# High parts of the FFN weights on ScalarE, and the block sums of the down weights in other buffers, shared between GpSimd and VectorE

### What is the reference?

```python
def conv_ffn(xn, w_up, conv_w, conv_b, w_down):
    u = xn @ w_up
    s = u.shape[1]
    up = jnp.pad(u, ((0, 0), (CONV_WIDTH - 1, 0), (0, 0)))
    c = conv_b
    for j in range(CONV_WIDTH):
        c = c + conv_w[j] * up[:, j:j + s]
    val, gate = jnp.split(c, 2, axis=-1)
    return (jax.nn.silu(gate) * val) @ w_down
```

### What was edited?

ScalarE makes the high part of the up weights, but for the first three slots of each layer's FFN, and of the weights for products 1, 5 and 2; GpSimd makes their low parts as the high ones come. Quarter 12 is loaded earlier, ahead of the last two units' up weights, into the third buffer. The sums get other buffers: GpSimd makes 12 - 11 in the chain buffer (ahead of its work for product 1) and 22 - 12 in the third buffer. VectorE makes the other two: the second, (22 - 12) + 11, ahead of the taps of a part's last unit, and the fourth, that minus 21, between the low parts of products 6 and 7. Product 6 now uses the second sum where it had 22 - (12 - 11), which is the same. Quarter 21 is loaded into the chain buffer once the low part of product 5 is done. In ScalarE's order of work the high part of a weight slot stands between the bias step and the SiLU of a unit.

The diff, cut to its core:

```diff
@@ -54,6 +54,7 @@
 C_COLS = C_CONV + 2 * 176
 
 RAW, SPLIT, SLOT, PIECE = 2, 3, 2048, 512
+THIRD, CHAIN = RAW, RAW + 1
 
 
 class Signal:
@@ -88,58 +89,72 @@
...
 
     def nth(self, slot):
 
-        return sum(self.by_pool[:slot + 1])
+        return sum(self.lo_by_pool[:slot + 1])
 
     def fetch(self, slot, buffer, kk, nn, pieces):
 
-        self.arrived[buffer] += 16 * (len(pieces) if buffer < RAW else kk)
+        self.arrived[buffer] += 16 * (kk if buffer == THIRD else len(pieces))
         self.raws.append((slot, buffer, kk, nn, pieces, self.free[buffer]))
         return self.arrived[buffer]
 
-    def add(self, kk, nn, pieces):
+    def take_slot(self, kk, nn, r, need, lo_by_pool, hi_by_act):
+
+        n = len(self.slots)
+        self.slots.append((kk, nn, r, need))
+        self.lo_by_pool.append(int(lo_by_pool))
+        self.hi_by_pool.append(int(not hi_by_act))
+        if hi_by_act:
+            self.highs[n] = self.acts
+            self.acts += kk * nn // PIECE
+
+    def add(self, kk, nn, pieces, hi_by_act=False):
 
         n, r = len(self.slots), self.turn
         need = self.fetch(n, r, kk, nn, pieces)
-        self.slots.append((kk, nn, r, need))
-        self.by_pool.append(1)
+        self.take_slot(kk, nn, r, need, True, hi_by_act)
         self.free[r] = [(self.split_done, self.nth(n))]
         self.turn = 1 - r
 
-    def add_group(self, kk, quarters):
+    def add_first_quarter(self, kk, quarter):
+
+        return self.fetch(len(self.slots), THIRD, kk, 512, [(0, quarter)])
+
+    def add_group(self, kk, quarters, arrived_12):
 
         g = Group(self, len(self.slots), kk, self.turn)
-        g.arrived = {}
+        g.arrived = {"12": arrived_12}
         g.arrived["11"] = self.fetch(g.first, g.a, kk, 512, [(0, quarters["11"])])
-        g.arrived["12"] = self.fetch(g.first + 1, g.b, kk, 512, [(0, quarters["12"])])
-        g.arrived["22"] = self.fetch(g.first + 3, RAW, kk, 512, [(0, quarters["22"])])
-        self.slots += [(kk, 512, None, None)] * 7
-        self.by_pool += [1, 1, 1, 0, 0, 0, 0]
-        self.free[g.a] = [(self.split_done, self.nth(g.slot("1"))), (self.combined, g.sums + kk)]
-        g.arrived["21"] = self.fetch(g.first + 2, g.a, kk, 512, [(0, quarters["21"])])
-        self.free[g.a] = [(self.split_done, self.nth(g.slot("2"))), (self.combined, g.sums + 4 * kk)]
-        self.free[g.b] = [(self.lo_by_dve, g.lows + 2)]
-        self.free[RAW] = [(self.lo_by_dve, g.lows + 3)]
-        self.combinations, self.acts, self.dves = g.sums + 4 * kk, g.highs + 4 * kk, g.lows + 4
-        self.turn = g.b
+        g.arrived["22"] = self.fetch(g.first + 1, g.b, kk, 512, [(0, quarters["22"])])
+        for m in Group.ORDER:
+            self.take_slot(kk, 512, None, None, m in Group.SPLIT_BY_POOL, True)
+        self.free[CHAIN] = [(self.split_done, self.nth(g.slot("5")))]
+        g.arrived["21"] = self.fetch(g.first + 2, CHAIN, kk, 512, [(0, quarters["21"])])
+        self.free[g.a] = [(self.lo_by_dve, g.lows + 1), (self.summed, g.sums + 2 * kk)]
+        self.free[THIRD] = [(self.lo_by_dve, g.lows + 2)]
+        self.free[g.b] = [(self.lo_by_dve, g.lows + 3)]
+        self.combinations, self.sums, self.dves = g.combined + 2 * kk, g.sums + 2 * kk, g.lows + 4
+        self.turn = g.a
         self.groups[g.first] = g
         return g
 
@@ -152,13 +167,33 @@
...
+
+    def high(self, act, n):
+
+        kk, nn, r, need = self.slots[n]
+        size = kk * nn
+        act.wait_ge(self.used, n - SPLIT + 1)
+        act.wait_ge(self.loaded[r], need)
+        for c in range(0, size, PIECE):
+            act.activation(self.hi[:, n % SPLIT, c:c + PIECE], self.raw[:, r, c:c + PIECE], ACT.Copy).then_inc(self.hi_by_act, 1)
+
+    def low(self, pool, n, raw):
+
+        kk, nn, _, _ = self.slots[n]
+        hi, lo = self.hi[:, n % SPLIT, :], self.lo[:, n % SPLIT, :]
+        for i in range(kk * nn // PIECE):
+            c = slice(i * PIECE, (i + 1) * PIECE)
+            pool.wait_ge(self.hi_by_act, self.highs[n] + i + 1)
+            ins = pool.tensor_tensor(lo[:, c], raw[:, c], hi[:, c].bitcast(F32), ALU.subtract)
+        ins.then_inc(self.split_done, 1)
 
     def halve(self, pool, n, raw):
 
@@ -201,8 +236,11 @@
                 n += 7
                 continue
             kk, nn, r, need = self.slots[n]
-            pool.wait_ge(self.loaded[r], need)
-            self.halve(pool, n, self.raw[:, r, 0:kk * nn])
+            if n in self.highs:
+                self.low(pool, n, self.raw[:, r, :])
+            else:
+                pool.wait_ge(self.loaded[r], need)
+                self.halve(pool, n, self.raw[:, r, 0:kk * nn])
             n += 1
         self.cut = n
@@ -218,66 +256,78 @@
 
 
     ORDER = ("1", "5", "2", "6", "7", "3", "4")
+    SPLIT_BY_POOL = ("1", "5", "2")
     LATE = ("6", "7", "3", "4")
 
     def __init__(self, weights, first, kk, a):
         self.W, self.first, self.kk, self.a, self.b = weights, first, kk, a, 1 - a
-        self.sums, self.highs, self.lows = weights.combinations, weights.acts, weights.dves
+        self.combined, self.sums, self.lows = weights.combinations, weights.sums, weights.dves
 
     def slot(self, m):
         return self.first + self.ORDER.index(m)
 
     def quarter(self, buffer, k):
-        return self.W.third[k] if buffer == RAW else self.W.raw[:, buffer, k * 512:k * 512 + 512]
-
-    def chain(self, k):
-        return self.W.chain[:, k * 512:k * 512 + 512]
+        if buffer == THIRD:
+            return self.W.third[k]
+        whole = self.W.chain if buffer == CHAIN else self.W.raw[:, buffer, :]
+        return whole[:, k * 512:k * 512 + 512]
+
+    def source(self, m, k):
+        return self.quarter({"1": self.a, "6": self.a, "7": THIRD, "3": self.b}.get(m, CHAIN), k)
 
     def gpsimd(self, pool):
 
         W, kk = self.W, self.kk
+        pool.wait_ge(W.loaded[THIRD], self.arrived["12"])
         pool.wait_ge(W.loaded[self.a], self.arrived["11"])
-        W.halve(pool, self.slot("1"), W.raw[:, self.a, 0:kk * 512])
-        pool.wait_ge(W.loaded[self.b], self.arrived["12"])
         if self.lows:
             pool.wait_ge(W.lo_by_dve, self.lows)
         for k in range(kk):
-            pool.tensor_tensor(self.chain(k), self.quarter(self.b, k), self.quarter(self.a, k), ALU.subtract).then_inc(W.combined, 1)
-        pool.wait_ge(W.combined, self.sums + kk)
-        W.halve(pool, self.slot("5"), W.chain[:, 0:kk * 512])
-        pool.wait_ge(W.loaded[self.a], self.arrived["21"])
-        W.halve(pool, self.slot("2"), W.raw[:, self.a, 0:kk * 512])
-        pool.wait_ge(W.loaded[RAW], self.arrived["22"])
-        pool.wait_ge(W.split_done, W.nth(self.slot("5")))
+            pool.tensor_tensor(self.quarter(CHAIN, k), self.quarter(THIRD, k), self.quarter(self.a, k), ALU.subtract).then_inc(W.combined, 1)
+        W.low(pool, self.slot("1"), W.raw[:, self.a, :])
+        pool.wait_ge(W.loaded[self.b], self.arrived["22"])
         for k in range(kk):
-            pool.tensor_tensor(self.chain(k), self.quarter(RAW, k), self.chain(k), ALU.subtract).then_inc(W.combined, 1)
+            pool.tensor_tensor(self.quarter(THIRD, k), self.quarter(self.b, k), self.quarter(THIRD, k), ALU.subtract).then_inc(W.combined, 1)
+        W.low(pool, self.slot("5"), W.chain)
+        W.low(pool, self.slot("2"), W.chain)
+
+    def second_sum(self, dve):
+
+        W = self.W
+        dve.wait_ge(W.split_done, W.nth(self.slot("1")))
+        for k in range(self.kk):
+            dve.wait_ge(W.combined, self.combined + self.kk + k + 1)
+            a = self.quarter(self.a, k)
+            dve.tensor_tensor(a, self.quarter(THIRD, k), a, ALU.add).then_inc(W.summed, 1)
+
+    def fourth_sum(self, dve):
+
+        W = self.W
+        dve.wait_ge(W.split_done, W.nth(self.slot("2")))
+        dve.wait_ge(W.summed, self.sums + self.kk)
+        for k in range(self.kk):
+            chain = self.quarter(CHAIN, k)
+            dve.tensor_tensor(chain, self.quarter(self.a, k), chain, ALU.subtract).then_inc(W.summed, 1)
+
+    def high(self, act, m):
+
+        W, n, kk = self.W, self.slot(m), self.kk
+        act.wait_ge(W.used, n - SPLIT + 1)
+        if m in "12":
+            act.wait_ge(*{"1": (W.loaded[self.a], self.arrived["11"]), "2": (W.loaded[CHAIN], self.arrived["21"])}[m])
         for k in range(kk):
-            pool.tensor_tensor(self.quarter(self.b, k), self.quarter(RAW, k), self.quarter(self.b, k), ALU.subtract).then_inc(W.combined, 1)
-        pool.wait_ge(W.lo_by_dve, self.lows + 1)
-        for k in range(kk):
-            pool.wait_ge(W.combined, self.sums + kk + k + 1)
-            pool.tensor_tensor(self.chain(k), self.chain(k), self.quarter(self.a, k), ALU.subtract).then_inc(W.combined, 1)
-
-    def source(self, m, k):
-        return self.quarter({"7": self.b, "3": RAW}[m], k) if m in "73" else self.chain(k)
-
-    def high(self, act, m):
-
-        W, n, i = self.W, self.slot(m), self.LATE.index(m)
```

(85 more changed lines are left out.)

### Where does the old version spend its time?

How to read it: one execution, slowest core, us unless ns; L and a number is a source line. 1 busy time by engine, 2 the same in 40 slices (tenths; PEclk the granted TensorE clock), 3 DMA queues, 4 the chain that set the end, 5 groups by cost and what they waited for, 6 DMA issues and landing times.

```text
span 1778.3 us, 25085 instructions
## 1 busy us (share of the span) xinstructions
PE 1716.6 (97%) x9548; PEld 1387.6 (78%) x9548; DVE 1136.7 (64%) x2133; ACT 642.4 (36%) x1388; POOL 1114.0 (63%) x1090
## 2 busy tenths in 40 slices
PE   9999999999999999999989989899999998998996
PEld 7876787797699777788768768697777986886784
DVE  6997734875633555437766765857773579369468
ACT  4636423214413444323212222356563333123124
POOL 8534556553185634358977978685344688879773
PEclk9999999999999999999999999999999999999998
DMA  6322223222332311133233224142212240430521
GB/s 189 106 70 101 67 79 94 71 84 50 109 101 81 118 48 48 48 88 102 72 95 103 86 75 121 51 133 72 72 48 72 72 131 31 135 119 24 141 73 48
DMA packets 174600, 152.46 MB, mean 86 GB/s; under 512 B 5720, under 2 KB 149464, under 8 KB 174480
## 3 DMA queue, kind: packets, MB, share of 16 engines
q1 hardware_dynamic: 172304, 148.32, 27.3%
q10 hardware_dynamic: 2176, 2.53, 0.4%
HBM read 147.65 MB, written 2.14 MB: 84 GB/s over the span
## 4 chain that ended last, share of the span: by engine, by line
PE 80%; DVE 15%; ACT 3%; issue 1%; DMA 0%; POOL 0%; SPq 0%; DVEq 0%; ACTq 0%
PE ps L428 65%; DVE w_lo L281 2%; DVE ffn_a_lo L2838 2%; DVE ffn_cv L2817 2%; PE ps L2363 2%; PE ps L2398 2%; PE ps L2383 2%; DVE h L2684 2%; DVE ffn_cv L2831 1%; PE ps L1830 1%; PE ps L499 1%; PE ps L1808 1%; ACT ffn_cv L2777 1%; DVE ffn_cv L2853 1%; DVE ffn_cv L2855 1%
## 5 line engine op out<-in xcount | busy, mean ns | idle before, releaser
L188 POOL TENSOR_SCALAR w_hi<-w_raw 128x512 fp32r<-128x512 f32 x468 | 289.3, 644 | 605.1 <-PE ps L428 605.1
L192 POOL TENSOR_TENSOR w_lo<-w_raw,w_hi 128x512 fp32r<-128x512 f32 x468 | 624.1, 1365 | 10.1
L428 PE MATMUL ps<-x_hi,w_hi 128*128 128x512 f32 (+2 forms) x1432 | 532.4, 372 | 0.8 <-DVE x_lo L700 0.4
L428 PE MATMUL ps<-x_hi,w_lo 128*128 128x512 f32 (+2 forms) x1432 | 522.5, 365 | 0.0
L428 PE MATMUL ps<-x_lo,w_hi 128*128 128x512 f32 (+2 forms) x1432 | 522.0, 365 | 0.0
L428 PEld LDWEIGHTS ps<-x_hi,w_hi 128*128 128x128 f32 (+1 forms) x1432 | 269.3, 188 | 60.8 <-issue 16.5
L428 PEld LDWEIGHTS ps<-x_hi,w_lo 128*128 128x128 f32 (+1 forms) x1432 | 269.3, 188 | 44.1
L428 PEld LDWEIGHTS ps<-x_lo,w_hi 128*128 128x128 f32 (+1 forms) x1432 | 269.6, 188 | 40.1
L2817 DVE SCALAR_TENSOR_TENSOR ffn_cv<-ps,col,ffn_cv 128x510 f32<-128x510 f32 (+1 forms) x176 | 131.8, 749 | 139.6 <-ACT ffn_cv L2777 134.9
L428 PE MATMUL ps<-w_hi,ffn_a_hi 128*128 128x512 f32 x308 | 128.5, 417 | 43.2 <-DVE ffn_a_lo L2838 29.0
L2777 ACT ACTIVATE ffn_cv<-ps,col 128x512 f32<-128x512 f32 x88 | 63.5, 772 | 193.0 <-PE ps L428 193.0
(11 more groups left out here) (394 smaller groups left out, 2864.8 us busy)
## 6 DMA issues: line engine op xcount, KB each, us to landing
w_raw<-w_up SPq DMA_DIRECT2D x88, 512.0 KB, 5.2
w_raw<-od_w_in SPq DMA_DIRECT2D x12, 1024.0 KB, 5.1
w_raw<-w_down SPq DMA_DIRECT2D x12, 1024.0 KB, 4.9
w_raw<-w_in_fox SPq DMA_DIRECT2D x10, 1024.0 KB, 5.4
w_raw<-w_in_dil SPq DMA_DIRECT2D x10, 1024.0 KB, 5.2
w_raw<-w_out SPq DMA_DIRECT2D x8, 1024.0 KB, 5.1
w_raw<-ev_w_in SPq DMA_DIRECT2D x6, 1024.0 KB, 5.6
w_third<-w_down SPq DMA_DIRECT2D x18, 256.0 KB, 5.3
```

The costliest lines, as they stand in the source:

```text
L188: ins = pool.tensor_scalar(hi[:, c:min(c + PIECE, size)], raw[:, c:min(c + PIECE, size)], 1.0, 1.0, ALU.mult, ALU.mult)
L192: ins = pool.tensor_tensor(lo[:, c:min(c + PIECE, size)], raw[:, c:min(c + PIECE, size)], hi[:, c:min(c + PIECE, size)].bitcast(F32), ALU. ...
L428: mm = pe.matmul(o, l, r, start=start and i == 0, stop=stop and i == 2, skip_group_check=again)
```

### What were the times without the change?

| what | before |
|---|---|
| time, median of 3 runs | 1778.32 us (1776.79 to 1780.09) |
| the profiled execution's own time | 1780.11 us |
| its span in the profile | 1778.3 us |
| TensorE (PE) busy | 1716.6 us, 97% |
| VectorE (DVE) busy | 1136.7 us, 64% |
| GpSimd (POOL) busy | 1114.0 us, 63% |
| ScalarE (ACT) busy | 642.4 us, 36% |
| mean granted clock of TensorE | 0.986 |

### Did it help?

Run time went down by 2.6%.

The changed kernel takes 1733.10 us (median of 4 runs, 1732.28 to 1733.84) against 1779.09 us (median of 4 runs, 1776.79 to 1780.09). The ratio is 0.9743, 95% interval 0.9726 to 0.9760: 46 us, or 2.6%, faster. The forecast was 1761 us with a range of 1750 to 1777, so the direction was right and the size was not.

What follows compares the result with a forecast made beforehand. TensorE bounds most of the span, VectorE, slowed by GpSimd, the part ends: 9.6 us saved less 5 to 6.5 paid, net 3 to 4.5 a part, 16 to 22 over six; 1761 us, eight in ten 1750 to 1777.

Steps and rivals of the forecast that it cites:

- Where the time is open to gain: TensorE's idle time before the first down-product matmul: 43.2 us, 29.0 behind VectorE's activation lows, about 7.2 us a part.
- What VectorE saves: Part with four k blocks: 3.2 us at activation lows, 2.2 at each of two weight lows, 2 at small sums; 9.6 us.
- GpSimd's silence: At each part's end, GpSimd, relieved of three high splits and two block sums, should fall silent some 10 us sooner.
- without a pause: Before the change, GpSimd is at the third split and block sums without a pause while VectorE is the chain.
- What VectorE pays: Two block sums VectorE does itself, 2.5 us each undisturbed, up to 5.6 us otherwise: 5 to 6.5 us a part.
- net of 3 to 4.5: Gain in us per part, somewhat less with three k blocks; 16 to 22 us over six parts, less a little.
- The way to a slower kernel: Quarter 21's late-loaded ScalarE high part and early block sum delay last activations 5 us beyond the return: about 1790 us; slower: 0.10.

### Why was the prediction right in its mechanism and too small?

**Main cause of the outcome.** A part end is the stretch from the bias step of a part's last unit to that of the next part's first unit. In it the down product is done as seven block products, in the order 1, 5, 2, 6, 7, 3, 4. Up to the first matmul of product 7 VectorE sets the pace there, and GpSimd's work beside it made its sums of two SBUF operands 1.9 to 3.4 times as long. The change makes GpSimd silent 9.6 us after the last unit's bias step, where its last block sum used to end 29.1 us after it. What shows the cause is a run of the changed kernel with six idle 128x512 sums for GpSimd at the very last part end, which nothing reads or waits for: that part end went from 42.5 to 48.7 us, and it had taken 48.2 us before the change. For the other five part ends the same is read from their traces, and from a run with narrow idle sums in the second layer alone, which lengthened its two part ends with four blocks from 51.7 to 56.3 us.

**Where the time is open to gain: right.** The forecast named TensorE's 43.2 us of idle time ahead of the down products, 7.2 us a part. 31.0 us of it went.

**What VectorE saves: right.** Forecast 9.6 us a part with four blocks; measured in the first part of the second FFN 10.0 us: 3.3 at the activation lows (5.1 to 1.8 us, start to next start), 2.2 and 2.4 at the weight lows of products 6 and 7, 2.2 at the four small sums (5.6 to 3.4 us). GpSimd's silence itself was mis-sized: it came 19.5 us sooner, where the forecast had some 10. It also took GpSimd's splits and sums of before to run without a pause; there was one of 1.8 us ahead of the fourth sum, which alters none of these terms.

**What VectorE pays: mis-sized, and the step that failed.** Forecast 5 to 6.5 us for the two block sums that it took over; measured 3.0. The fourth sum takes 2.4 us, as a sum that nothing disturbs was forecast to. The second one also takes 2.4 us, but delays the path by 0.6 us alone. VectorE comes to this point 0.3 us before the last bias step begins and would have to wait for that step's first result; the taps start 2.07 us after the bias step begins, where they started 1.46 us after it before the change. GpSimd is idle just then, so nothing slows the sum either. The outcome is in the start of TensorE's first matmul of product 7, here in the first part of the second FFN, the kernel before first, then the changed one:

```profile
1509.78 0.47 PE L428 MATMUL ps<-w_hi,ffn_a_hi 128*128 128x512 f32 x1 [2.09 <-DVE h L2684]
```

```profile
1479.41 0.47 PE L480 MATMUL ps<-w_hi,ffn_a_hi 128*128 128x512 f32 x1 [1.69 <-DVE h L2732]
```

From the bias step (1478.76 and 1455.47) this is 31.0 us before and 23.9 us now: 7.1 us gained, where the forecast had a net of 3 to 4.5. It is 7.1 us in each of the four parts with four blocks and 5.7 us in each of the two with three, 39.7 us in all.

**The clock: left out, a smaller miss.** The forecast counted idle time alone. Waits of TensorE are followed by stretches at half speed here, in which the same matmuls take longer. Windows of the same part end, the first of the second FFN, before the change: length, TensorE's busy time, those of its weight loads, VectorE, ScalarE and GpSimd, and TensorE's granted clock:

```profile
1490.00:1496.00 6.00, 3.84 (x17) 2.84 (x16) 6.00 (x5) 2.83 (x5) 6.00 (x5) 1.00 0.00 0
1496.00:1502.00 6.00, 4.66 (x13) 3.18 (x13) 6.00 (x8) 3.53 (x7) 4.17 (x4) 0.72 0.00 0
...
1510.00:1520.00 10.00, 10.00 (x38) 8.06 (x38) 7.67 (x14) 0.00 (x0) 2.66 (x5) 0.83 0.79 211
```

TensorE is busy for 53.4 us in this part end before and for 50.0 after, and in the whole span for 15.5 us less. That is a third of the gain by the count of busy and idle time, but not a third of its causes. The first slow stretch lies ahead of product 7, where VectorE sets the pace: TensorE waits for it twice more behind that stretch, 1.25 and 2.09 us, and at full speed would have waited longer. Only the second one, behind the last wait, comes on top of VectorE's path: from the first matmul of product 7 to the end of the part end it was 29.1 us and is 27.7, so 1.4 us a part with four blocks. At the part end that leads from the first FFN into the second layer's mixer it went the other way: a slow stretch now begins there just behind the start of product 7, and 1.3 us of the 5.7 are lost again. Over the six part ends some 4 of the 44 us come from behind the start of product 7. That slow stretches lie at every part end could have been read beforehand; how much of them is open to gain depends on which of them has a wait behind it.

Low clock and idle time came back together in the runs with idle work: put into the second layer alone, it brought further low-clock stretches there and not in the first; put into the last part end alone, it took the clock of that stretch from 0.92 to 0.83. The two are not in proportion, though. With the block sums moved and the high parts left on GpSimd, TensorE was idle for 4.9 us in the part end instead of 6.8, and yet the clock was 0.91 instead of 0.94; with the two moved sums back on GpSimd it was idle for 3.6 us, at a clock of 1.00. The Trainium skill, "TensorE: Matmul & The Clock Gate", Part 1, says that the clock of the array is set by how busy it has been recently; this trace agrees in that each of the two slow stretches above (0.72 and 0.83) begins within about 1.1 us after a wait of over 2 us has ended.

**The way to a slower kernel: real, but small.** ScalarE's high part of quarter 21 does wait for its load ahead of the last SiLU, 1.8 us, but the SiLU then starts 5.3 us after the bias step instead of 4.7 us. It would have mattered with GpSimd making that part: with the block sums moved and the high parts left on GpSimd, TensorE waited 17.8 us for such parts, and the kernel took 1771.9 us.

**Why the two halves need each other.** The block sums alone gave 7 us (1771.9), ScalarE's high parts alone 10 us (1769.1), both together 46. With the sums alone, product 2's weights come late, as GpSimd splits them wholly after the late load. With the high parts alone, GpSimd still does block sums beside the last activation lows, which take 5.1 us as before, and TensorE waits 27.2 us for them. Each half removes one limit and leaves the other, which is nearly as long. Both the silence and the timely operands are needed. Of the high parts those of the down weights matter: with those of the up weights back on GpSimd the kernel took 1735.8 us. And the sums that moved to VectorE are better there although VectorE sets the pace: with them back on GpSimd it took 1745.0 us.

The size is explained by what VectorE pays, 3.0 us instead of 5 to 6.5, which makes 7.1 us a part of a net of 3 to 4.5, and by 1.4 us of clock behind it, which the forecast put at nothing. This division was read from the traces, not isolated by a run: none kept the clock at full speed in spite of idle time, and none placed the second sum where it would delay the path by its full length.

### What carries over to other kernels?

Where VectorE is on the path with sums of two SBUF operands, count GpSimd's instructions beside it as VectorE's own time, each about as long as itself; taking work from GpSimd there can pay more than taking it from VectorE, and idle work put beside it tests this in one run. Charge work that moves onto the path with its delay at the place where it lands, not with its length: 2.4 us of it cost 0.6 us here, as the engine would have waited there. Half-speed time of TensorE counts on top of a gain only behind the stage's last wait for another engine; ahead of such a wait it is hidden in it. Where two parts of a change each move little, look in each trace for the wait that took the place of the one removed, before judging the whole by the sum of the parts.

### What did the runs show of the hardware?

A VectorE sum of 128x256 takes 0.41 us alone and 1.40 to 1.51 us beside GpSimd sums of 128x512, which take 1.4 to 1.5 us themselves; in these rows VectorE moves at about one instruction for each of GpSimd's. Four tap steps, whose inputs are one PSUM and one SBUF tensor, take 3.09 to 3.10 us in either case. The Trainium skill, "SBUF — State Buffer", section "Who interferes with whom", says that a VectorE instruction with two SBUF inputs contends with a GpSimd instruction that reads SBUF, and that one with at most one SBUF input does not, outside the modes that use both port pairs. The trace agrees with both. The form of GpSimd's instructions counts too: beside sums of 128x128 (0.73 us each at the median, one after the other with a wait between) the same VectorE sum of 128x512 took about 0.8 us instead of 0.62, beside those of 128x512, which came without a wait between, 1.3 us on average in the three activation lows. How much of this is the width and how much the wait between was not separated by a run.
